# Gate weights loaded two expert steps ahead, panels in pairs 2, 3, 5 and 6, and a tenth weight buffer

**Profiler page.** One profiled execution on the slowest core, in us unless ns is written; L12 is line 12 of the kernel. 1 busy time (PEld: TensorE's weight loads), 2 busy tenths in 40 slices (PEclk: granted clock), 3 DMA queues, 4 the chain that ended last, 5 costly groups with the idle time before them and its releaser, 6 DMA issues.

```text
span 1649.6 us, 17919 instructions
## 1 busy us (share of the span) xinstructions
PE 1566.4 (95%) x7374; PEld 890.2 (54%) x7374; DVE 588.9 (36%) x1058; ACT 449.1 (27%) x850; POOL 71.6 (4%) x78
## 2 busy tenths in 40 slices
PE   9999999999999999999999999999999988989875
PEld 7888877777788887343453453363354233232221
DVE  4555566656676666211221230221211101110105
ACT  4444455555655443100120130130021010010000
POOL 1100022322100000000000000000000000000000
PEclk9999999999999999999999999999999999999998
DMA  9855654454475846899999999999999999999996
GB/s 331 280 187 178 191 163 137 152 201 153 151 269 183 294 161 228 346 424 427 416 392 429 417 422 419 424 416 408 422 418 425 427 424 426 428 424 425 428 411 258
DMA packets 108798, 540.86 MB, mean 328 GB/s; under 512 B 7656, under 2 KB 10408, under 8 KB 77488
## 3 DMA queue, kind: packets, MB, share of 16 engines
q1 hardware_dynamic: 107136, 533.36, 82.0%
q0 software_dynamic: 1152, 4.24, 0.7%
q10 hardware_dynamic: 432, 2.16, 0.4%
HBM read 537.60 MB, written 2.15 MB: 327 GB/s over the span
## 4 chain that ended last, share of the span: by engine, by line
PE 77%; DMA 20%; DVE 1%; issue 1%; ACT 0%; SPq 0%; POOL 0%; DVEq 0%
PE PS L863 38%; PE PS L1133 17%; DMA ring<-in_w 14%; PE PS L1148 10%; PE PS L1110 3%; DMA ring<-in_w_ple_gate 3%; DMA QKT<-in_w_ple_gate 2%; PE PS L1175 1%; DMA XH_too<-in_w 1%; PE PS L955 1%; PE PS L976 1%; PE PS L966 1%; PE PS L1199 1%; PE PS L900 1%; DMA ring<-in_w_in 0%
## 5 line engine op out<-in xcount | busy, mean ns | idle before, releaser
L863 PE MATMUL PS<-W,XH 128*128 128x512 f32 x1536 | 485.9, 398 | 11.9 <-DVE W L1603 11.9
L1297 DVE TENSOR_TENSOR W<-ring,W 128x512 fp32r<-128x512 f32 x392 | 271.6, 700 | 189.3 <-ACT W L586 185.9
L863 PEld LDWEIGHTS PS<-W,XH 128*128 128x128 f32 x1536 | 287.3, 190 | 88.2 <-issue 25.4
L586 ACT CAST W<-ring 128x512 fp32r<-128x512 f32 x392 | 242.1, 621 | 227.1 <-PE PS L863 224.4
L863 PE MATMUL PS<-W,XL 128*128 128x512 f32 x768 | 302.3, 394 | 0.0
L1133 PE MATMUL PS<-ring,gates 128*64 128x512 f32 x1152 | 261.3, 597 | 18.9 <-DMA ring<-in_w 18.9
L1133 PEld LDWEIGHTS PS<-ring,gates 128*64 128x64 f32 x1152 | 78.3, 136 | 190.1 <-issue 149.5
L863 PEld LDWEIGHTS PS<-W,XL 128*128 128x128 f32 x768 | 145.8, 190 | 31.5
L1133 PE MATMUL PS<-QKT,gates 128*64 128x512 f32 x688 | 155.9, 597 | 6.1 <-DMA QKT<-in_w 5.8
L1659 DVE TENSOR_TENSOR X<-PS,X 128x512 f32<-128x512 f32 x56 | 38.7, 692 | 224.8 <-PE PS L1175 224.8
L1148 PE MATMUL PS<-ring,gates 128*64 128x512 f32 x464 | 102.9, 594 | 2.7 <-issue 2.5
(11 more groups left out here) (229 smaller groups left out, 919.5 us busy)
## 6 DMA issues: line engine op xcount, KB each, us to landing
ring<-in_w SPq DMA_DIRECT2D x72, 2048.0 KB, 19.7
QKT<-in_w SPq DMA_DIRECT2D x43, 2048.0 KB, 18.7
ring<-in_w_in SPq DMA_DIRECT2D x66, 1024.0 KB, 5.3
ring<-in_w SPq DMA_DIRECT2D x64, 1024.0 KB, 12.6
QKT<-in_w SPq DMA_DIRECT2D x56, 1024.0 KB, 13.6
XH_too<-in_w SPq DMA_DIRECT2D x10, 2048.0 KB, 24.1
ring<-in_w_o SPq DMA_DIRECT2D x16, 1024.0 KB, 5.1
ring<-in_w_pa SPq DMA_DIRECT2D x8, 1024.0 KB, 5.4
```

Of the source, the lines that this page charges most:

```text
L586: act.copy(WH[:, n % UBUF, :], slot(d)[:, UNIT * q:UNIT * q + UNIT]).then_inc(wh_ready, 1)
L863: mm = pe.matmul(ps[:, t, :], a, b, start=(first and q == 0 and i == 0), stop=(last and q == count - 1 and i == 2), skip_group_check=True)
L1297: dve.tensor_tensor(WL[:, n % UBUF, :], slot(d)[:, UNIT * q:UNIT * q + UNIT], WH[:, n % UBUF, :].bitcast(F32), ALU.subtract).then_inc(wl_r ...
```

**Starting point.**

| | before |
|---|---|
| median of the runs | 1652.17 us |
| the profiled execution's own time | 1651.45 us |
| its span in the profile | 1649.6 us |
| mean granted TensorE clock | 0.991 |
| TensorE busy (PE) | 1566.4 us, 95% |
| VectorE busy (DVE) | 588.9 us, 36% |
| ScalarE busy (ACT) | 449.1 us, 27% |
| moved by DMA | 540.86 MB, mean 328 GB/s |
| chain of waits: PE / DMA | 77% / 20% |

**Reference program.**

```python
h = x @ w_in[i]
qa, ka, va, qb, kb, vb, ga, gb = jnp.split(h, SPLITS, axis=-1)
...   # ya: windowed attention with sinks; yb: chunked attention with relative bias
merged = jax.nn.sigmoid(ga) * (ya @ w_pa[i]) + jax.nn.sigmoid(gb) * (yb @ w_pb[i])
x = layer_norm(ALPHA * x + merged @ w_o[i], ln1_g[i], ln1_b[i])
combine = grouped_top2_combine(xt, w_router, b_router).astype(x.dtype)
for e in range(N_EXPERTS):                       # 16 experts
    he = jax.nn.silu(xt @ w1[i, e]) * (xt @ w3[i, e])
    moe = moe + combine[:, e:e + 1] * (he @ w2[i, e])
ple = jax.nn.sigmoid(x @ w_ple_gate[i]) * (p[i] @ w_ple[i])
x = layer_norm(ALPHA * x + moe.reshape(B, S, D) + ple, ln2_g[i], ln2_b[i])
```

**Modification.** The gate's loads stand two steps earlier in the order; the panels go with pairs 1, 2, 4 and 5 (from 0) and are computed behind steps 8, 9, 12, 13 and 15 instead of 8, 10, 12 and 14; pair 5 is written out. A tenth buffer lies in `gates`, and half of the first LayerNorm's gain and bias rows is loaded later, into the same place as the first half. Smaller edits: the second set of transposes of x comes two units earlier, 25 filler transposes instead of 30 during the routing, the mask is signalled before the weights are normalised, `hidden(it, 1)` comes before the panel's addition, and the last w2 load is in two halves.

```diff
-GATED = 4
+WRITTEN = 5
+PANEL_OF = {pair: j for j, pair in enumerate((1, 2, 4, 5))}
+GATE_STEPS = (8, 9, 12, 13)
+PLE_STEP = 15
...
-            if pair >= 1 and u in (8, 12):
-                items.append(("g", pair - 1, (u - 8) // 4))
-            if pair >= 1 and u == 14:
-                items.append(("p", pair - 1))
+            if pair in PANEL_OF:
+                if u + 2 in GATE_STEPS[::2]:
+                    items.append(("g", PANEL_OF[pair], GATE_STEPS[::2].index(u + 2)))
+                if u + 2 == PLE_STEP:
+                    items.append(("p", PANEL_OF[pair]))
...
-FIRST_SLOTS = [7, 3, 4, 5, 6, 1, 2, 0, 8]
-LENT = (5, 6, 7, 8)
+FIRST_SLOTS = [7, 9, 3, 4, 5, 6, 1, 2, 0, 8]
+LENT = (5, 6, 7, 8, 9)
...
+        slot_at += [gates[:, :, :, :].rearrange("q r k t -> q (r k t)")[:, KT * SEQ // 2:KT * SEQ // 2 + PW]]
...
             sp.wait_ge(units_used, 4 * K_MOE)
-            load_item(8)
+            load_item(1)
             sp.wait_ge(ev_dve, P_O + NP_ + 1)
             load_item(0)
...
             sp.wait_ge(z_used, NP_)
-            for h in range(2):
-                ln1_half(h)
+            ln1_half(0)
+            load_item(9)
+            sp.wait_ge(x1_ready, 1)
+            ln1_half(1)
...
-                if n % 4 == 0:
-                    pe.wait_ge(x_in[n // 4], 16 * TT)
-                    transpose_x(X, range(n, n + 4), X_BANKS)
+                if n in (0, 2):
+                    pe.wait_ge(x_in[n // 2], 16 * TT)
+                    transpose_x(X, range(2 * n, 2 * n + 4), X_BANKS)
...
-            turn_over(30)
+            turn_over(25)
...
-                    if panel is not None and u in (8, 10, 12, 14):
-                        if u == 8:
+                    if panel is not None and u in GATE_STEPS:
+                        if u == GATE_STEPS[0]:
                             pe.wait_ge(acc_written, it(8, 0))
                             pe.wait_ge(lo_ready, H_P + 1)
-                        ple_gate(panel, (u - 8) // 2)
-                        if u == 14:
-                            ple(panel)
+                        ple_gate(panel, GATE_STEPS.index(u))
+                    if panel is not None and u == PLE_STEP:
+                        ple(panel)
```

More of the change, by code:

```diff
@@ L71, in expert_items @@
     items = []
-    for pair in range(1 + GATED):
+    for pair in range(1 + WRITTEN):
         for u in range(STEPS):
             items.append(("e", pair, u))
-            if pair >= 1 and u in (8, 12):
-                items.append(("g", pair - 1, (u - 8) // 4))
-            if pair >= 1 and u == 14:
-                items.append(("p", pair - 1))
+            if pair in PANEL_OF:
[3 more added lines that the diff above has]
+                    items.append(("p", PANEL_OF[pair]))
     return items
@@ L91, with released @@
 N_ITEMS = len(ITEMS)
-FIRST_SLOTS = [7, 3, 4, 5, 6, 1, 2, 0, 8]
-LENT = (5, 6, 7, 8)
+FIRST_SLOTS = [7, 9, 3, 4, 5, 6, 1, 2, 0, 8]
+LENT = (5, 6, 7, 8, 9)
+def released(n):
+    if n >= N_ITEMS:
+        return (1 + WRITTEN) * STEPS + n - N_ITEMS
+    item = ITEMS[n]
+    if item[0] == "e":
+        return item[1] * STEPS + item[2]
+    pair = [q for q in PANEL_OF if PANEL_OF[q] == item[1]][0]
+    return pair * STEPS + (GATE_STEPS[2 * item[2] + 1] if item[0] == "g" else PLE_STEP) + 0.5
 def item_slots():
     slots, before = [], []
-    free = [(s, None) for s in FIRST_SLOTS]
+    free = [(n - 100, s, None) for n, s in enumerate(FIRST_SLOTS)]
     for n in range(N_ITEMS + 2 * STEPS):
-        s, b = free[n]
+        free.sort(key=lambda f: f[0])
+        _, s, b = free.pop(0)
         slots.append(s)
@@ L105, in item_slots @@
         if n >= len(FIRST_SLOTS) or s not in LENT:
-            free.append((s, n))
-        if n < N_ITEMS and ITEMS[n] == ("p", GATED - 1):
-            free.append((5, "x1"))
+            free.append((released(n), s, n))
+        if n < N_ITEMS and ITEMS[n] == ("p", NP_ - 1):
+            free.append((released(n) + 0.1, 5, "x1"))
     return slots, before
@@ L251, in build @@
         PH, PL = [SR_[:, 512 * i:512 * i + 512].rearrange("q (k t) -> q k t", t=SEQ) for i in range(2)]
-        g1h = (S_, gates[:, 1, 0:4, :].rearrange("q a b -> q (a b)"))
-        b1h = (PT_, gates[:, 1, 4:8, :].rearrange("q a b -> q (a b)"))
+        g1h, b1h = S_, PT_
         gT = gbT[:, 0, :, :].rearrange("q c i -> q (c i)")
@@ L323, in build @@
         x_back = sem("x_back")
+        last_in = [sem("last_in0"), sem("last_in1")]
         const_in = sem("const_in")
@@ L384, in looped @@
         def looped(i):
-            return lambda per, extra: i * per + ((GATED + 1) * per + extra)
+            return lambda per, extra: i * per + ((WRITTEN + 1) * per + extra)
         H_Y, H_M, H_X1, H_P = 8, 12, 16, 24
@@ L456, in load_item @@
                 if ITEM_BEFORE[n] == "x1":
-                    sp.wait_ge(units_used, U_MOE + GATED * GATE_UNITS)
+                    sp.wait_ge(units_used, U_MOE + NP_ * GATE_UNITS)
                 elif ITEM_BEFORE[n] is not None:
@@ L482, in _ @@
                         if k == K_M + 8:
-                            load_item(1)
+                            load_item(2)
                         if k == K_M + 13:
                             sp.wait_ge(lo_ready, H_Y + 4)
-                            load_item(2)
+                            load_item(3)
             for j in range(NP_):
@@ L492, in _ @@
                         sp.wait_ge(units_used, 4 * K_O)
-                        load_item(3)
+                        load_item(4)
                     if k == K_O + 10:
-                        load_item(4)
+                        load_item(5)
             assert k == K_MOE
-            for n in range(5, 8):
-                sp.wait_ge(wl_ready, 4 * (K_MOE - RING + 2 * (n - 4)))
+            for n in range(6, 9):
+                sp.wait_ge(wl_ready, 4 * (K_MOE - RING + 2 * (n - 5)))
                 load_item(n)
             sp.wait_ge(units_used, 4 * K_MOE)
-            load_item(8)
+            load_item(1)
             sp.wait_ge(ev_dve, P_O + NP_ + 1)
@@ L506, in ln1_half @@
                 c = slice(h * (D // 2), (h + 1) * (D // 2))
-                sp.dma_start(g1h[h], ln1_g[:, c].partition_broadcast(P).rearrange("p a d -> p (a d)")).then_inc(gb_in, 16)
-                sp.dma_start(b1h[h], ln1_b[:, c].partition_broadcast(P).rearrange("p a d -> p (a d)")).then_inc(gb_in, 16)
+                sp.dma_start(g1h, ln1_g[:, c].partition_broadcast(P).rearrange("p a d -> p (a d)")).then_inc(gb_in, 16)
+                sp.dma_start(b1h, ln1_b[:, c].partition_broadcast(P).rearrange("p a d -> p (a d)")).then_inc(gb_in, 16)
             sp.wait_ge(z_used, NP_)
-            for h in range(2):
-                ln1_half(h)
+            ln1_half(0)
+            load_item(9)
+            sp.wait_ge(x1_ready, 1)
+            ln1_half(1)
             for n in range(len(FIRST_SLOTS), N_ITEMS):
@@ L518, in pair_loads @@
                 for u in range(steps):
-                    sp.wait_ge(weights_used, i * STEPS + ((GATED + 1 + between) * STEPS + u - RING_LOOP + 1))
+                    sp.wait_ge(weights_used, i * STEPS + ((WRITTEN + 1 + between) * STEPS + u - RING_LOOP + 1))
                     load_step(N_ITEMS + u, pair, u)
-            with sp.Fori(0, NPAIR - 2 - GATED) as i:
-                pair_loads(i + (GATED + 1), i)
+            if NPAIR - 2 > WRITTEN:
+                with sp.Fori(0, NPAIR - 2 - WRITTEN) as i:
+                    pair_loads(i + (WRITTEN + 1), i)
             sp.wait_ge(routed, 1)
-            n_rest = sp.value_load(n_more_t[0:1, 1:2], min_val=NPAIR - 2 - GATED, max_val=NPAIR * MAXPASS - 2 - GATED)
-            with sp.If(n_rest > NPAIR - 2 - GATED):
-                with sp.Fori(NPAIR - 2 - GATED, n_rest, NPAIR) as i:
+            n_rest = sp.value_load(n_more_t[0:1, 1:2], min_val=NPAIR - 2 - WRITTEN, max_val=NPAIR * MAXPASS - 2 - WRITTEN)
+            with sp.If(n_rest > NPAIR - 2 - WRITTEN):
+                with sp.Fori(NPAIR - 2 - WRITTEN, n_rest, NPAIR) as i:
                     pair_loads(NPAIR - 1, i)
@@ L533, in _ @@
                 u = UPS + c
[L534 to L538, removed]
+                sp.wait_ge(weights_used, n_rest * STEPS + ((WRITTEN + 1) * STEPS + u - RING_LOOP + 1))
+                parts = ((0, nk),) if c < len(LAST_W2) - 1 else ((0, nk // 2), (nk // 2, nk))
+                for half, (a, b) in enumerate(parts):
+                    for e in range(2):
+                        sp.dma_start(item_kn(N_ITEMS + u, width, CW * e, CW)[:, a:b, :], rows(w2[0][NE - 2 + e], k0 + a, b - a, c0, width)
+                                     ).then_inc(experts_in[ITEM_SLOT[N_ITEMS + u]] if len(parts) == 1 else last_in[half], 16)
+            sp.wait_ge(units_used, U_MOE + NP_ * GATE_UNITS)
             sp.dma_start(g2, ln2_g.partition_broadcast(P).rearrange("p a d -> p (a d)")).then_inc(ln2_in, 16)
@@ L745, in _ @@
             act.wait_ge(routed, 1)
```

(54 more changed lines are left out.)

**Predicted.** TensorE was taken to bound the first stretch, the expert-weight transfers the last. From 1652.2 us it took off 2.0 (start), 1.1 (routing) and 1.0 (stream's rest), giving 1648.1 us, range 1644.5 to 1651.8.

**Outcome.** Change in run time: +0.78%.

The changed kernel takes 1665.2 us (median of four runs, 1664.15 to 1666.82) against 1652.16 us: a ratio of 1.0078, 95% interval 1.0061 to 1.0095, so 13.0 us slower. Forecast were 1648.1 us and a range up to 1651.8.

What follows compares the result with a forecast made beforehand.

Steps and rivals of the forecast that it cites:

- the new order of the loads: Expert steps: earlier w_ple_gate loads, the pair without a panel and the sixth written pair only reorder a full stream; gain nothing.
- The way to a loss that it named: Panel pairs: early-held buffers and consecutive panel halves pause the stream about 1.5 us in each of four; 1652.6 us; slower: 0.07.
- The start: Second set of x transposes, two units earlier: TensorE's stop from 17.77 to 19.85 us vanishes, saving 2.0 us.
- The routing: Before the expert steps: 25 fillers instead of 30 and the earlier mask let TensorE go on 1.1 us sooner.
- The stream's rest: About 645 to 658 us: tenth buffer's step and half a LayerNorm row load fill it; net 1.5 us, counted 1.0.

**Why the prediction was wrong.**

**What set the time.** The main cause of the 13.0 us is the place of the gate's weights (w_ple_gate, with the smaller w_ple) in the one ordered stream of loads, two expert steps ahead of their use. With that place alone put back the kernel took 1653.96 us instead of 1665.2, so it accounts for 11.2 us. Computing the panel quarters behind steps 8, 9, 12 and 13 costs 3.4 us more (1661.78 us with the quarters alone spread out again), and the pair without a panel between costs nothing that can be seen (1665.18 us with the panels alone put back to four pairs in a row). The last two were measured with the loads early. With all three put back the kernel took 1650.21 us.

**The step that failed.** The prediction gave the new order of the loads nothing, because the stream of weights is full and "whatever TensorE no longer waits for at a panel it waits for at the next expert step". It set 5.0 us of stream against 3.45 us of TensorE for a step. That leaves out the panel: a step with a quarter behind it takes TensorE 9.2 us (3.58 and 5.66). Per panel pair the two are almost equally long: from 900 to 1000 us of the kernel before TensorE is busy for 96.35 us while the stream runs at 417 GB/s, and behind its last wait in a panel pair TensorE works without a stop to the end of the w1 and w3 steps, for 54 us or more (926.19 to 980.47 us). In such a balance the order decides. Gate weights that cannot be used yet make TensorE stand for 5.0 us in front of step 7, in which it does nothing; the steps 7 and 8 (11.1 us with their additions), which with the loads at their use are done before the last wait, join the heaviest stretch of the pair. That grows from 56.1 us with the loads at their use to 65.7 us, begins only 2.5 us sooner (920.39 against 922.84 us), and so ends later. There TensorE sets the pace: the queue issues no load from 957.95 to 966.87 us, when a step ends and gives its buffer back, and the stream drops to 350 and 313 GB/s in 10 us windows where it was 422 and 418. A stream that has rested does not catch up: 413 GB/s over 700 to 1600 us against 421.

That the place of the loads costs 11.2 us is shown. How much of it is the wait in front of an expert step, and how much that a buffer filled early is missing to the stream, is not. For the wait speak the loads one step ahead instead of two: 1665.71 us, the same loss, with the same kind of wait (6.0 us); the stretch behind it is 5 us shorter (60.6 us) but begins 5.4 us later. Against the wait as the only cause speaks that keeping the gate's buffers until two expert steps later, with no expert step behind the gate's weights, cost 19.9 us. In the place looked at it held a buffer for 19 us more, so it does not price the hold in the changed kernel.

**TensorE's clock adds to it.** In the changed kernel the granted clock falls to a mean of 0.70 in the 10 us behind the 5.0 us wait (920 to 930 us), between its levels of 2.4 and 1.2 GHz, is back at 1.00 from 930 us on, and the 16 matmuls of step 7 take 6.45 us instead of 3.58. The Trainium skill says the same in "TensorE: Matmul & The Clock Gate", section "Part 1: The HAM clock gate": the slow clock is the resting state, and activity lifts it; the trace agrees. The kernel before had such falls too (0.66 from 790 to 800 us), behind its waits for the split. Over the four panel pairs the first work behind the wait takes 6.30, 6.45, 5.50 and 6.05 us and not 3.58 in the changed kernel, 10.0 us too much; in the kernel before it takes 8.34, 5.72, 7.30 and 7.34 us and not 5.66, 6.1 us too much. So the slow clock accounts for about 3.9 of the 13.0 us, an estimate that agrees with the 4.1 us by which TensorE's busy time grew.

**The way to a loss that it named** had the right two edits, early loads holding a buffer and consecutive quarters letting TensorE fall behind, but not TensorE's wait for a step behind the gate's weights, and it was sized at 1.5 us for each of four pairs. Together the four panel pairs grew by 19.4 us (532.9 to 552.3), of which the two pairs without a panel gave back 4.8 us (228.6 to 223.8). The 1.5 us are the one pause seen in the kernel before (transfer engines 0.85 busy for 10 us), which is what the old order caused and no bound for another order.

**The start.** Forecast were 2.0 us for the earlier transposes, read as the time from 17.77 to 19.85 us in the chain. Measured: 0.85 us (24.99 against 25.84), or 1.0 us with the 0.17 us by which the first matmuls began later in the changed kernel (11.50 against 11.33). The chain leaves TensorE after the first four transposes, since they release the eviction; the other twelve keep it busy up to about 19.07 us (they start at 17.16 and last 1.91), and only 0.78 us was idle. A hole in the chain of waits is not a hole in the engine.

**The routing**, five fillers fewer and the mask before the normalisation, came out somewhat below its forecast: 1.1 us expected, 0.8 measured (1.83 us sooner at the first expert step, less the 1.03 us by which the changed kernel was ahead when the routing began, 631.34 against 632.37 us). The fillers do not set the time there any more; the chain of waits runs over VectorE and ScalarE until 637.46 us, with the mask at the end of it.

**The stream's rest**, filled by a tenth buffer, was to give 1.0 us. From 640 to 700 us the changed kernel moves 288 GB/s and the kernel before 272, 0.96 MB or 2.3 us of stream, 1.8 of which is TensorE's own earlier start: about 0.5 us for the tenth buffer. One term of that sum was misread: the later half of the LayerNorm rows did not go into the rest but stands in front of the first refill (issued at 656.99 us, the refill at 657.84, where before the refill was issued at 655.77). With the three edits put back 1.8 us of all these gains reach the end; in that kernel's trace the lead is 3.2 us after the first panel pair, 1.2 after the second and 0.5 after the third. A reason that fits is that in the heavy part of a panel pair TensorE and not the stream sets the pace, so that loads which are ahead find no free buffer; no run tests it. The forecast let every gain pass through to the end.

**Not tested:** the halved last load, the tenth buffer and the mask ahead of the normalisation each by itself, and buffers given to loads by the order of their release, which is also in the diff and stayed in every run of the changed kernel.

**What to carry to other kernels.**

In one in-order stream, moving a load forward moves another back. Ask whether the engine has work in hand for the whole time of the load put in front; here it had not, and the work that it could not do in its idle time came on top of the heaviest stretch. Where engine and stream are each within a few per cent of the limit over a period, look at the period's heaviest stretch and at what the stream does there, and don't take "the stream is full" for a bound that absorbs any order. Read the idle time of an engine from its own timeline; the chain of waits may leave an engine that is still busy.

**What the runs showed of the hardware.**

After waits of 5.0 to 5.6 us TensorE took 5.50 to 6.45 us in the changed kernel for 16 matmuls that take 3.58 us at full clock, so the wait of 5.0 us cost nearly 8 us. Behind waits of about 3 us for the split it varied from pair to pair: 24 split matmuls took 8.34 us after one of 3.2 us (792.52 us), and 5.72 us after one of 2.8 us (926.19 us), both in the kernel before. And a loss of 19.9 us came from nothing but giving a buffer back late twelve times in 192 steps, by 19 us in the place looked at.
